# Regrouping the stages of a hybrid attention and recurrence layer on eight cores

**Profiler page.** The page is one execution under the profiler, slowest core; times in us unless marked ns, Lnnn a source line. Parts: engine busy times, 40 slices in busy tenths (PEclk is TensorE's granted clock), DMA queues, the critical chain, the costliest instruction groups (busy, mean ns, idle before and its releaser), DMA issues. The chain is left out here.

```text
span 2353.6 us, 29164 instructions; the slowest of 8 cores (2326.0 to 2353.6 us)
## 1 busy us (share of the span) xinstructions
PE 1948.0 (83%) x11693; PEld 1688.0 (72%) x11693; DVE 1274.0 (54%) x1961; ACT 895.2 (38%) x1406; POOL 252.7 (11%) x243
## 2 busy tenths in 40 slices
PE   6399999998999888888997988896987488765787
PEld 3178888887898777788996877885885376653565
DVE  0277677754236954546337775554446544443675
ACT  1452222244325533336323643333344343223464
POOL 3220000001000211102004021101110110001000
PEclk9699999999999998999997989998988587677799
DMA  6446555624533211122534221121521010009783
GB/s 223 138 152 206 191 187 173 201 90 152 143 121 99 72 59 51 46 96 93 167 118 133 82 74 45 51 76 56 188 72 63 20 35 1 5 1 303 274 295 110
DMA packets 89174, 274.35 MB, mean 117 GB/s; under 512 B 7856, under 2 KB 36304, under 8 KB 81488
## 3 DMA queue, kind: packets, MB, share of 16 engines
q1 hardware_dynamic: 89040, 272.48, 35.7%
HBM read 262.07 MB, written 10.38 MB: 116 GB/s over the span
## 5 line engine op out<-in xcount | busy, mean ns | idle before, releaser
L221 PE MATMUL banks<-h_lo,ffn_w_hi 128*128 128x512 f32 (+2 forms) x1056 | 400.8, 380 | 29.7 <-DVE h_lo L474 29.7
L223 PE MATMUL banks<-h_hi,ffn_w_hi 128*128 128x512 f32 (+2 forms) x1056 | 385.6, 365 | 0.0
L222 PE MATMUL banks<-h_hi,ffn_w_lo 128*128 128x512 f32 (+2 forms) x1056 | 384.6, 364 | 0.0
L617 DVE TENSOR_TENSOR ffn_w_lo<-ffn_raw,ffn_w_hi 128x1024 fp32r<-128x1024 f32 x198 | 245.8, 1247 | 181.1 <-ACT ffn_w_hi L612 176.5
L612 ACT CAST ffn_w_hi<-ffn_raw 128x1024 fp32r<-128x1024 f32 x198 | 205.0, 1046 | 204.4 <-PE banks L223 193.8
L770 DVE SCALAR_TENSOR_TENSOR x_x<-banks,kept_gate,x_x 128x256 f32<-128x256 f32 (+2 forms) x352 | 181.5, 546 | 127.8 <-PE banks L223 127.7
L221 PEld LDWEIGHTS banks<-h_lo,ffn_w_hi 128*128 128x128 f32 x1056 | 205.2, 194 | 51.5 <-DVE h_lo L474 30.9
L221 PE MATMUL banks<-ffn_a_lo,ffn_w_hi 128*128 128x512 f32 (+2 forms) x528 | 204.9, 388 | 44.4 <-DVE x_x L770 16.0
L222 PEld LDWEIGHTS banks<-h_hi,ffn_w_lo 128*128 128x128 f32 x1056 | 204.9, 194 | 20.5 <-issue 2.4
L223 PEld LDWEIGHTS banks<-h_hi,ffn_w_hi 128*128 128x128 f32 x1056 | 204.1, 193 | 15.6
L2090 ACT CAST sc_guess<-banks 128x512 f16<-128x512 f32 x156 | 91.4, 588 | 293.6 <-PE banks L2264 239.8
(11 more groups left out here) (417 smaller groups left out, 3922.6 us busy)
## 6 DMA issues: line engine op xcount, KB each, us to landing
ffn_raw<-in_w_ffn_dram SPq DMA_DIRECT2D x198, 512.0 KB, 3.9
late_w<-in_w_ada_late_dram SPq DMA_DIRECT2D x64, 512.0 KB, 4.9
own_w_raw<-in_w_gu_dram SPq DMA_DIRECT2D x22, 1024.0 KB, 7.4
ada_ada_w<-in_w_ada_dram SPq DMA_DIRECT2D x6, 2048.0 KB, 8.9
own_w_raw<-in_w_down_dram SPq DMA_DIRECT2D x11, 1024.0 KB, 7.2
proj_raw<-in_w_rw_dram SPq DMA_DIRECT2D x20, 512.0 KB, 4.3
own_w_raw<-in_w_gate_dram SPq DMA_DIRECT2D x8, 1024.0 KB, 21.2
last_raw<-in_w_rw_dram SPq DMA_DIRECT2D x15, 512.0 KB, 4.2
```

The costliest lines, as they stand in the source:

```text
L221: pe.matmul(out, whi, alo, start=start, stop=False)
L222: pe.matmul(out, wlo, ahi, start=False, stop=False)
L223: return pe.matmul(out, whi, ahi, start=False, stop=stop)
L617: dve.tensor_tensor(self.lo[:, n % FF_RING], self.raw[:, n % FF_RAW], self.hi[:, n % FF_RING].bitcast(F32), ALU.subtract).then_inc(self.k. ...
```

**Old kernel.**

| measure | before |
|---|---|
| time, median of 3 runs | 2360.35 us (2357.82 to 2410.72) |
| the profiled execution's own time; its span | 2355.38 us; 2353.6 us |
| cores' spans | 2326.0 to 2353.6 us |
| mean granted TensorE clock | 0.897 to 0.903 of full speed |
| busy: TensorE, VectorE, ScalarE, GpSimd | 83%, 54%, 38%, 11% |
| DMA | 274.35 MB, mean 117 GB/s |
| high part of a 1 MB own weight piece, ScalarE (L2722) | 49 of mean 1901 ns |
| low part of it, VectorE (L2727) | 49 of mean 2291 ns |

**Task.**

```python
mod = silu(c) @ w_ada + b_ada                       # 9 rows; the same for the context
x = x + 0.5 * mod[2] * swiglu(modulated_norm(x, norm_ffn1, mod, 0), wg1, wu1, wd1)
p = modulated_norm(x, norm_mix, mod, 3) @ w_in      # q, k, v, recurrence columns, gates
o_na = na_attention(q, k, v, kc, vc, na_rpb)        # a window of 8 x 16 and the context
feats = rwkv_prep(token_shift(p[rw_columns]), ...)  # decays, normed keys, ...
_, _, y = rwkv_bidir(feats, s_ctx_f, s_ctx_b)       # scans in both directions
o_rw = rwkv_out(y, feats, r_k, ln_w, ln_b)
g_na, g_rw = split(sigmoid(p[gates] + b_gate))
x = x + mod[5] * ((g_na * (o_na @ p_na) + g_rw * (o_rw @ p_rw)) @ w_out)
x = x + 0.5 * mod[8] * swiglu(modulated_norm(x, norm_ffn2, mod, 6), wg2, wu2, wd2)
return rmsnorm(x, norm_final)
```

**Patch.**

- `modulation`: the first norm of the first token block runs between its pieces; x is loaded after the second of six weight pieces, and the first three FFN weight pieces are loaded at its end. The first window holds only `FfnStart`.
- The second norm of the last block and its ten columns go to the front of the fourth window, behind the last FFN. The fifth window is gone.
- The first steps of `Inputs` (squares of keys, their sums, turned values) become a task `Early` beside the shifts; value columns come before key columns. `Inputs` has 11 ticks instead of 15.
- A scan tick takes 0.75, 1.9 and 0.6 front ticks in the three scans, instead of 0.9; a tick of `Finish` takes 1.2 instead of 1.
- The gates leave `own_rows` and become a task `Gates` after attention in the last window, and that task ends with loading the first seven pieces of own weights.

```diff
-def modulation(nc, k):
+def modulation(nc, k, weights):
...
-            load_x(sp, k, 0)
-            sp.wait_ge(k.x_loaded, XB[0])
+                if i == 1:
+                    load_x(sp, k, 0)
+            for n in range(FF_RAW):
+                weights.load(sp, n)
...
+            copy(0)
+            copy(1)
+            act.wait_ge(k.x_loaded, XB[0])
+            for kt in range(KT):
+                act.activation(squares[:, kt], x[:, kt], ACT.Square).then_inc(squared, 1)
+            copy(2)
+            act.wait_ge(inv_ready, 1)
+            act.activation(rstd[:], inv[:], ACT.Sqrt).then_inc(rstd_ready, 1)
+            copy(3)
+            act.wait_ge(gained, 2)
+            for i in range(SCALE_END, N):
+                n = KT // (N - SCALE_END)
+                for kt in range((i - SCALE_END) * n, (i - SCALE_END + 1) * n):
+                    scaled(kt)
+                copy(i)
...
+class Early(Task):
+    length = 13
+    # act: squares of keys, turned values copied; pe: values turned, sums; dve: floor, reciprocal
...
+class Beside(Task):
+    def __init__(self, one, other, later):
+        self.one, self.other, self.later = one, other, later
+        self.length = max(one.length, later + other.length)
...
 class Inputs(Task):
-    length = 15
+    length = 11
...
-        return 2 if n < 5 else 5 if n < 11 else 4
+        return 2 if n < 1 else 5 if n < 7 else 4
...
 class Scan(Task):
...
-        return 3 if n < SETTLE else 0.9
+        return 3 if n < SETTLE else (0.75, 1.9, 0.6)[self.group.g]
...
 class Finish(Task):
+    def rate(self, n):
+        return 1.2
...
 class LastColumns(LastProject):
-    LEAD = 3
+    LEAD, EACH = 3, 2
...
+class LastShift(Task):
+    length = STREAMS + 2
...
+class Gates(Task):
+    LEAD, EACH = 2, KT // 2
+    PIECES = 2 * COLS
...
+            if t == self.length - 2:
+                sp.wait_ge(sem["proj_lo"], self.z0 + self.PIECES)
+                sp.wait_ge(sem["proj_ready"], self.o0 + self.PIECES)
+                self.prefetch(sp)
...
+        pe.wait_ge(sem["own_loaded"], 16 * 5)
+        pe.wait_ge(sem["na_scaled"], HEADS)
+        for z in range(self.PIECES):
+            n, part = divmod(z, 2)
+            pe.wait_ge(sem["proj_lo"], self.z0 + z + 1)
+            if n >= 2 and part == 0:
+                pe.wait_ge(sem["proj_evicted"], self.o0 + n - 1)
+            for kt in range(self.PK):
+                of = part * self.PK + kt
+                mm = three(pe, k.ps[:, 1 + n % 2], self.own_hi[:, of], self.own_lo[:, of], self.whi[:, z % 2, kt],
+                           self.wlo[:, z % 2, kt], of == 0, of == KT - 1)
+                if kt == self.PK - 1:
+                    mm.then_inc(sem["proj_ready"], 1)
+                yield
...
 def own_rows(...):
-            load(0)
-            for part, buf in enumerate((own_hi, own_lo)):
-                sp.dma_start(buf[:].bitcast(F32), k.d_own[part]).then_inc(own_loaded, 16)
-            load(1)
-            sp.dma_start(gate[:], k.d_bias_rows).then_inc(bias_loaded, 16)
-            for n in range(2, RAW):
-                load(n)
...
-            pe.wait_ge(own_loaded, 32)
-            for n in range(GATES):
-                if n >= 2:
-                    pe.wait_ge(gated, n - 1)
-                token_rows(n, [ps[:, n % 2]] * 2, lambda kt: (own_hi[:, kt], own_lo[:, kt]))
...
-            windows = [([first[0]], [FfnStart(k, weights, late)]),
-                       ([first[1]], [ffn[0]]),
-                       ([second[0], kept_own, project[0], shifts[0], inputs[0], scans[0], first[2]], [ffn[1]]),
-                       ([second[1], project[1], shifts[1], inputs[1], scans[1]], [ffn[2]]),
-                       ([second[2]], []),
-                       ([last_columns, inputs[2]], [last_keys]),
-                       ([scans[2], Finish(k, scans[2])], [attention])]
+            windows = [([], [FfnStart(k, weights, late)]),
+                       ([first[0]], [ffn[0]]),
+                       ([second[0], kept_own, project[0], shifts[0], inputs[0], scans[0], first[1]], [ffn[1]]),
+                       ([second[1], project[1], shifts[1], inputs[1], scans[1]], [ffn[2], second[2], last_columns]),
+                       ([shifts[2], inputs[2]], [last_keys]),
+                       ([scans[2], Finish(k, scans[2])], [attention, gates])]
```

More of the change, by code:

```diff
@@ L295, in modulation @@
     N = M_EARLY * D // COLS
+    SCALE_END = 2 * D // COLS
+    first = TOKENS[0]
+    x, hi, lo = k.x[0], k.h_hi[0], k.h_lo[0]
     with Phase(nc, "ada") as ph:
@@ L333, in _, with scaled, piece @@
                 act.copy(rows[:, i % 2], ps[:, i % 2]).then_inc(rows_copied, 1)
+            def scaled(kt):
+                act.wait_ge(xn_ready, kt + 1)
+                if kt >= 2:
+                    act.wait_ge(lo_ready, kt - 1)
+                for to in (h[:, kt % 2], hi[:, kt]):
+                    for a, n, v in first.segs:
+                        mm = act.activation(to[:, a:a + n], xn[:, kt, a:a + n], ACT.Identity, bias=k.mod[:, kt, v:v + 1],
+                                            scale=k.gain[:, 0, v, kt:kt + 1])
+                mm.then_inc(hi_ready, 1)
+            copy(0)
[13 more added lines that the diff above has]
+                copy(i)
         @block.tensor
         def _(pe):
+            def piece(i):
+                if i >= 2:
+                    pe.wait_ge(rows_copied, i - 1)
+                pe.wait_ge(loaded[i % 2], 16 * (i // 2 + 1))
+                for kt in range(KT):
+                    mm = pe.matmul(ps[:, i % 2], sc[:, kt, :], w[:, i % 2, kt, :], start=kt == 0, stop=kt == KT - 1)
+                mm.then_inc(rows_ready, 1)
             def turn(i):
@@ L345, in _ @@
             pe.wait_ge(silu_ready, 1)
[L346 to L355, removed]
+            piece(0)
+            piece(1)
+            turn(0)
+            piece(2)
+            turn(1)
+            for kt in range(KT):
+                pe.wait_ge(squared, kt + 1)
+                mm = pe.matmul(ps[:, 4, 0:first.tn], k.ones[:], squares[:, kt], start=kt == 0, stop=kt == KT - 1)
+            mm.then_inc(summed, 1)
+            turn(2)
+            piece(3)
+            turn(3)
+            piece(4)
+            piece(5)
+            turn(4)
+            turn(5)
         @block.vector
@@ new lines, with both, pe, act @@
+class Beside(Task):
[3 more added lines that the diff above has]
+    def rate(self, n):
+        return self.one.rate(n)
+    def both(self, one, other):
+        for n in range(self.length):
+            next(one, None)
+            if n >= self.later:
+                next(other, None)
+            yield
+    def pe(self, pe):
+        return self.both(self.one.pe(pe), self.other.pe(pe))
+    def act(self, act):
+        return self.both(self.one.act(act), self.other.act(act))
+    def dve(self, dve):
+        return self.both(self.one.dve(dve), self.other.dve(dve))
+    def pool(self, pool):
+        return self.both(self.one.pool(pool), self.other.pool(pool))
+    def sp(self, sp):
+        return self.both(self.one.sp(sp), self.other.sp(sp))
@@ L1512, in dve @@
         k.in_steps = c.n
[L1515 to L1544, removed]
@@ new lines, with __init__, half, split_at @@
+class Gates(Task):
+    LEAD, EACH = 2, KT // 2
+    PK = KT // 2
+    COLS = 2 * D // BANK
+    PIECES = 2 * COLS
+    def __init__(self, k, at, end, last, d_gates, prefetch):
+        self.k, self.d_gates, self.prefetch = k, d_gates, prefetch
+        self.z0, self.o0 = last.z0 + last.pieces, last.o0 + last.outs
+        place = Place(k.nc, "gates", at, end)
+        self.whi, self.wlo = [place.sb(f"w_{x}", [P, 2, self.PK, BANK], F32R) for x in ("hi", "lo")]
+        self.own_hi, self.own_lo = [place.sb(f"own_{x}", [P, KT, CH], F32R) for x in ("hi", "lo")]
+        self.raw0 = at
+        self.gate_at = place.at
+        self.gate = place.sb("rows", [P, 2 * D])
+        self.raw1 = place.at
+        self.raw = place.sb("raw", [P, 2, self.PK, BANK])
+        self.length = self.LEAD + self.EACH * self.PIECES + 3
+    def half(self, n):
+        return self.gate[:, n * BANK:(n + 1) * BANK]
+    def split_at(self, z):
+        return max(self.LEAD + self.EACH * (z - 1) + 1, z)
+    def split_now(self, t):
+        return [z for z in range(self.PIECES) if self.split_at(z) == t]
+    def sp(self, sp):
+        k, sem = self.k, self.k.sem
+        def load(z):
+            if z >= 2:
+                sp.wait_ge(sem["proj_lo"], self.z0 + z - 1)
+            n, part = divmod(z, 2)
+            sp.dma_start(self.raw[:, z % 2], self.d_gates[n][:, part * self.PK:(part + 1) * self.PK]).then_inc(
+                k.proj_loaded[(self.z0 + z) % 2], 16)
+        sp.wait_ge(sem["na_hi"], 1)
+        for z in range(2):
+            load(z)
+        for part, buf in enumerate((self.own_hi, self.own_lo)):
+            sp.dma_start(buf[:].bitcast(F32), k.d_own[part]).then_inc(sem["own_loaded"], 16)
```

(104 more changed lines are left out.)

978 lines of the change are left out of this document (513 added, 465 removed).

**After the run.** Run time went down by 4.0%.

The changed kernel takes 2258.74 us (median of 4 runs, 2256.62 to 2277.38), the kernel before 2359.09 us on the same chip: a ratio of 0.9598, 95% interval 0.9533 to 0.9662, so about 100 us less. The forecast was 2237 us, 22 us under the measured time; its range, 2200 to 2285 us, holds it. Some executions ran with the cores of one die at a lower clock and took some per cent longer; ratios leave them out, and so do the medians given with the experiments.

A forecast was written before the change was run, and what follows sets the result against it. Three stretches were taken to have a serial part that the change hides: start, middle and end. 33 + 45 + 8 + 58 - 16 - 5 = 123 us less than 2360 gave 2237 us, range 2200 to 2285.

The forecast's parts named there:

- 33 us at the start: Start: first norm ran alone from 67.9 to 119.4 us; hiding it brings the first FFN some 33 us earlier.
- 45 in the middle: Second scan's window: norm's idle TensorE time, part of the columns' gaps and half of the scan's idle time go, 45 us.
- 58 behind the barrier: Barrier to first merged row: 67 us of gates, about 9 us for two splits remain, 58 us saved.
- 8 us for shorter inputs of the recurrence: Shorter inputs in all three blocks together give 8 us more.
- 16 us beside the last scan: Last scan: eight gate pieces, 1.9 us ScalarE and 2.3 us VectorE each, interrupt it; 16 us against the gain.
- 5 for late weights: Last keys' first weights wait for the scan; 5 us against the gain.
- 43 us of waits for gate weights: Of the 67 us between barrier and first merged row, 43 us are waits for weights.
- 9.9 us for the transfer of x: Start: x, 9.9 us of transfer in the timeline, delays the weight pieces.
- The prediction's strongest objection: Second and last scan each lose about 50 us, second FFN stays DMA-bound: 2330 us; chance within 2%: 0.05.

**Why the prediction was right in its range and off in its terms.**

The forecast was 2237 us, 123 us less than before, from three serial stretches whose TensorE idle time the change fills (33 us at the start, 45 in the middle, 58 behind the barrier) and 8 us for shorter inputs of the recurrence, less what the moved work costs (16 us beside the last scan, 5 for late weights). Measured were 2258.74 us, about 100 us less. The direction held, and the mechanism held in the first two stretches. The failed step is the price of the gates beside the last scan: 16 us were put for it, and the last scan with its final stage grew by 35.1 us. That the sum is only 22 us off is in part luck: 15.5 us that no term held, in the blocks before the second scan, made up for most of the 19 us by which this price was too low.

**The main cause.** The work is the same (274.34 against 274.35 MB, 11,693 matmuls in both), and stretches in which TensorE waited are now filled: its idle time fell by 75 us, its busy time by 22 (mean of eight cores). By stretch, mean of three cores: 26.2 us at the start, 23.5 from the first FFN to the second scan, 33.4 from the second to the last scan, and 19.9 from the last scan to the end (55.0 less in the own rows, the serial part behind the last scan; 35.1 more in the last scan and the final stage that turns its result into the recurrence's output). Three of these were tested. With the first norm put back alone behind the modulation, the first FFN was 22 us later and nothing behind it made up for that. With the FFN's ticks beside the second scan back at 0.9 for each of the scan's, the stretch to the last scan was 20.9 us longer, 17 of them TensorE idle time. With the gates alone behind the last scan, the way from the final stage to the first merged row (the first step of the own rows that needs the gates) was 47.2 us longer and the scan with its final stage 29.5 us shorter; with the gates' work left out, the scan with its final stage was 25.4 us shorter than in the changed kernel. Not tested are 12.5 of the 33.4 us and the 23.5 us before the second scan.

**The gates beside the last scan: the term that was mis-sized.** The gates are a product for the core's own tokens: eight weight pieces, each split by ScalarE and VectorE, and 96 matmuls. They stood behind the barrier and now run beside the last scan. The prediction put 58 us saved in the own rows against 16 us for gates interrupting the last scan. The 58 were 55.0. The 16 were 35.1: 25.4 for the gates' work and 9.7 that stay when this work is left out, of which the cause is open. Two other kernels with the same last scan and gates took 291.1 and 291.5 us for scan and final stage, where the changed kernel took 285.0, so the 25.4 may be up to 32. The estimate of 16 counted eight interruptions by vector and scalar work of about 2 us each. It left out the matmuls, in a window where (on core 1, before) TensorE was already busy for 182 of 247 us at a granted clock of 0.79. Over the last scan and its final stage TensorE was busy for 193.7 us without the gates' work and for 213.4 with it, and idle for 66.0 and 71.6: the matmuls lengthened the stretch by their own time instead of going into its gaps. About half of them fell into the final stage, a chain of 36.4 us, and made it 50.3 us; with the gates left out, or done before it, it took 36.4 and 37.4 us. So the change at the end nets 19.9 us, not 42. Of the 55.0 us that the own rows gave, 30.7 are TensorE busy time that left them with the gates, and 24.3 are idle time. Earlier loads alone could not have given them: of the 43 us of waits for gate weights that the chain before showed, 36.7 are one wait, and TensorE was busy for 25.8 of these with the gates' matmuls (core 6, before):

```profile
2131.15:2167.84 36.69, 25.75 (x84) 19.07 (x84) 14.86 (x8) 13.63 (x9) 3.09 (x2) 0.85 0.99 323
```

So at most some 17 of the 43 us were to be had by loading earlier (6.5 + 36.7 - 25.8, an estimate from these rows). What the early load is worth by itself no run shows.

**The start: 33 us forecast, 26.2 measured.** Before, the first norm ran alone between the modulation and the first FFN; now it runs between the modulation's pieces. The first matmul of the FFN did come 35 us earlier. The prediction took 9.9 us for the transfer of x; the timeline has this length for a row of three instructions that issue loads of x, and not for a transfer. What x and the norm's own work between the pieces cost is that the modulation's last row came 13.7 us later (81.2 instead of 67.4 us). And one wait of the old serial norm was not removed, only moved: ScalarE's queue stood for 9.1 us, in the middle of the norm's squares, for the late modulation's input rows, and it stands for 8.1 us for them now, within the FFN's first units, where TensorE then has nothing for 4.6 us and VectorE waits 10.4 us for late weights. Their loads are issued only when the modulation is over, as before.

**The middle: 45 less 5 us forecast, 33.4 measured.** The last norm and the columns behind it (products of the normed rows) were moved beside the second scan, and the pace was set so that 308 of 309 pieces of that work are issued before the scan ends. That was right: on core 1 the columns' last matmul starts at 1607.9 us and the scan's last at 1608.7. But the norm kept half of its idle time: TensorE was busy for 10.8 of 20 us. The pace makes 20.9 of the 33.4 us; the other 12.5 have no run of their own.

**The blocks before: 8 us forecast for shorter inputs in all, 23.5 measured.** From the first FFN to the second scan the kernel was quicker than any term said. On core 1, from the first scan on, TensorE was busy for 488 us before and 478 after with as many matmuls (3293 and 3317), and idle for 77 and 65 us; the granted clock was 0.91 to 0.93 and then 0.95. So about half is less idle time and half the same work at a higher clock, of which no run here shows what raised it. It is not the new pace of the first scan: with the pace there back at 0.9, the second scan began within 2 us of the same time.

**The other side.** The prediction's strongest objection was that the second scan's chain would be stretched, and the last scan's by the gates, by about 50 us each. The second was, from 169.7 to 229.3 us, but what stood behind it fell from 305.0 to 212.1 us. The last scan and its final stage grew by 35.1 us.

The Trainium skill, TensorE: Matmul & The Clock Gate, "What's actually happening", says that "the default state is throttled, and activity releases the throttle". The traces agree: after a stretch with few matmuls, those of 512 columns start 0.43 us apart from 84.2 to 89.0 us, at a granted clock of 0.50 (1.2 GHz), and after these dense ones 0.24 us apart from 89.3 us on, at 1.00 (2.4 GHz); in 20 us that hold the last norm the clock was 0.58. That filling gaps also lifts the clock of a whole stretch is not shown here. The kernel's mean clock was 0.90 before and 0.92 after, but with the second scan's pace back at 0.9 that stretch had 0.89 against 0.88, and the last scan with its final stage had 0.77 before, 0.78 with the gates in it and 0.76 with them left out (mean of eight cores).

**What to carry to other kernels.**

Price work that is moved beside a chain by all its parts, matmuls included, and by how full the engines are there: here 47 us of work alone (TensorE busy for 30 of them) became 25 to 32 us beside the scan, of which 20 were TensorE's own time. What was hidden is in the main the rest, splits and waits for loads: the gaps that TensorE has in the last scan were as long with the gates' matmuls as without. A wait for a load that runs in parallel with other work on the same path is not time to be saved; take the load away in thought and ask what ends next. And the pace at which two lists of work are interleaved mattered most where it decided what was left over to run alone (1.9 or 0.9 beside the second scan: 21 us); where all of the work fits inside the window anyway, 0.6 or 0.9 made 3 to 10 us, which these runs do not resolve further.

**What the runs showed of the hardware.**

With its DMA engines busy nearly all the time, a core moved 322 GB/s in the 23 us behind the barrier (core 4) and 350 GB/s in the 15 us ahead of the merge (core 1). On core 2 of the changed kernel it was more, while the own weights were loaded ahead of the barrier:

```profile
2046.00:2066.00 20.00, 4.75 (x11) 3.46 (x11) 15.03 (x15) 9.02 (x6) 0.00 (x0) 0.59 1.02 429
```

The Trainium skill, DMA: Bandwidth & Descriptors, "Specifications", gives about 358 GB/s as the limit of one core's memory side. These 429 GB/s, held for 20 us, are above it, and the measurement decides.

A load issued behind seven pieces of 1 MB landed late, and later the closer it stood behind them: the gain rows took 23.1 us when the pieces had been asked for 15 us before, and 29.8 us when they were asked for 7 us before, in one execution each.

Single executions of one kernel differ by several us in one and the same stretch (the start ranged from 130.4 to 136.5 us over five kernels with the same start, the last scan with its final stage from 285.0 to 291.5 over three), so effects under 5 us in this document are not claimed as causes.
